# Token rows scattered by slot instead of gathered by token, attention's first units inside the last projection chunk, and an early square-root table

**Trace summary.** One profiled execution on the slowest core, in us unless ns is written; L12 is line 12 of the kernel. 1 busy time (PEld: TensorE's weight loads), 2 busy tenths in 40 slices (PEclk: granted clock), 3 DMA queues, 4 the chain that ended last, 5 costly groups with the idle time before them and its releaser, 6 DMA issues.

```text
span 1241.3 us, 14640 instructions
## 1 busy us (share of the span) xinstructions
PE 1186.5 (96%) x5612; PEld 520.7 (42%) x5612; DVE 275.9 (22%) x816; ACT 206.9 (17%) x482; POOL 83.9 (7%) x125
## 2 busy tenths in 40 slices
PE   8999999999997999999999899989999999999895
PEld 7876533333332333334446556533333333333331
DVE  3424311111110111112233735311111111111113
ACT  1401211111111111111123742211111111111111
POOL 0000100000000000000100430200000000000000
PEclk9999999999998999999999999999999999999999
DMA  9965599999999999999993026699999999999994
GB/s 352 408 266 233 219 426 400 433 436 427 435 426 428 428 430 432 433 419 406 333 306 142 1 96 249 263 429 425 435 428 427 430 431 432 432 431 429 432 418 180
DMA packets 43757, 452.53 MB, mean 365 GB/s; under 512 B 3281, under 2 KB 7441, under 8 KB 25793
## 3 DMA queue, kind: packets, MB, share of 16 engines
q1 hardware_dynamic: 40288, 440.55, 85.7%
q0 software_dynamic: 2704, 9.23, 2.2%
q10 hardware_dynamic: 720, 2.12, 0.4%
HBM read 448.74 MB, written 3.15 MB: 364 GB/s over the span
## 4 chain that ended last, share of the span: by engine, by line
PE 77%; DMA 13%; ACT 4%; DVE 3%; issue 2%; POOL 0%; DVEq 0%; POOLq 0%; SPq 0%; ACTq 0%
PE bank L790 29%; PE bank L801 15%; PE bank L810 8%; DMA ring<-in_l_expert_w_down 6%; DMA ring<-in_l_gate_up 6%; PE bank L549 6%; PE bank L494 4%; PE bank L521 4%; ACT work L1143 2%; PE bank L512 1%; PE bank L879 1%; PE bank L677 1%; DMA work<-x_rows,ints 1%; PE bank L660 1%; PE bank L649 1%
## 5 line engine op out<-in xcount | busy, mean ns | idle before, releaser
L790 PE MATMUL bank<-ring,work 128*64 128x512 f32 x1024 | 455.7, 598 | 14.2 <-DMA ring<-in_l_gate_up 7.2
L791 PE MATMUL bank<-ring,work 128*64 128x512 f32 x1024 | 455.9, 598 | 0.0
L790 PEld LDWEIGHTS bank<-ring,work 128*64 128x64 f32 x1024 | 135.6, 137 | 320.8 <-issue 311.1
L801 PE MATMUL bank<-ring,work 128*64 128x512 f32 x512 | 232.2, 596 | 7.0 <-DVE work L1604 5.1
L802 PE MATMUL bank<-ring,work 128*64 128x512 f32 x512 | 232.3, 597 | 0.0
L1604 DVE TENSOR_TENSOR work<-work,bank 128x256 f32<-128x256 f32 x64 | 27.0, 421 | 616.5 <-ACT work L1135 616.5
L810 PE MATMUL bank<-work 64*128 64x512 f32 x512 | 127.2, 615 | 9.9 <-DVE work L1632 2.1
L791 PEld LDWEIGHTS bank<-ring,work 128*64 128x64 f32 x1024 | 135.5, 137 | 0.0
L801 PEld LDWEIGHTS bank<-ring,work 128*64 128x64 f32 x512 | 69.8, 138 | 152.5 <-issue 146.2
L1139 ACT ACTIVATE work<-bank 128x512 f32<-128x512 f32 x62 | 37.0, 597 | 579.5 <-PE bank L791 579.5
L443 POOL COPY work<-work 128x512 f32 x62 | 38.3, 618 | 793.1 <-PE bank L791 750.5
(11 more groups left out here) (240 smaller groups left out, 745.8 us busy)
## 6 DMA issues: line engine op xcount, KB each, us to landing
ring<-in_l_gate_up SPq DMA_DIRECT2D x60, 4096.0 KB, 24.7
ring<-in_l_expert_w_down SPq DMA_DIRECT2D x64, 2048.0 KB, 26.7
ring<-in_l_w_in SPq DMA_DIRECT2D x9, 2048.0 KB, 19.9
ring<-in_l_gate_up SPq DMA_DIRECT2D x8, 2048.0 KB, 32.2
ring<-in_l_w_out SPq DMA_DIRECT2D x2, 2048.0 KB, 20.8
ring<-in_l_w_out SPq DMA_DIRECT2D x8, 512.0 KB, 15.0
ring<-in_l_w_in SPq DMA_DIRECT2D x4, 512.0 KB, 7.7
work<-in_l_ln_g POOLq DMA_DIRECT2D x4, 512.0 KB, 11.9
```

The costliest lines, as they stand in the source:

```text
L790: mm(bank[4][0:64, :], window[:, k, :], wg[:, k, :], start=(k == 0), stop=(k == KT - 1))
L791: last = mm(bank[4][64:128, :], window[:, k, :], wu[:, k, :], start=(k == 0), stop=(k == KT - 1))
L801: mm(bank[6][0:64, :], hin[:, k, :], wd[:, k, 0:512], start=(k == 0), stop=(k == 3))
```

**Old kernel.**

| | before |
|---|---|
| median of 3 runs | 1243.54 us (1243.21 to 1244.32) |
| profiled execution, its time | 1243.29 us |
| its span in the profile | 1241.3 us |
| TensorE matmul busy | 1186.5 us, 96% |
| VectorE busy | 275.9 us, 22% |
| ScalarE busy | 206.9 us, 17% |
| moved by DMA | 452.53 MB, mean 365 GB/s |

**Task.**

```python
# layer 1 mixer: 16 heads of 64, 4 key/value groups
q, kc, vc, ks, vs, kw, vw, gl = jnp.split(x @ w_in, cuts, axis=-1)
q, kc, ks, kw = [_rope(t, cos, sin) for t in (q, kc, ks, kw)]
kcmp, vcmp = _compress(kc, ...), _compress(vc, ...)
o = g0 * softmax(q kcmp) vcmp + g1 * softmax(q ks[selected]) vs + g2 * softmax(q kw) vw
# each layer
x = _layernorm(DN_ALPHA * x + mixer(x), g1, b1)
x = _layernorm(DN_ALPHA * x + _hier_moe(x), g2, b2)
# _hier_moe: best of 4 groups, then the best 2 of its 8 experts, for each token
order = jnp.argsort(e_flat)              # 512 slots: tokens ordered by expert
ys = (silu(xs @ w_gate[e]) * (xs @ w_up[e])) @ w_down[e]
y = jnp.zeros((T, D)).at[tok_s].add(ys * w_s)
```

**Modification.** Rows: each token's row is scattered from `x_tok` to its two slots of `slot_rows` by four indirect DMAs, two for each tile of tokens, as soon as `slot` is known; then SyncE's queue reads the four blocks of 128 slots with plain DMAs, ahead of expert 3's weights. The store of `x_tok`, the token numbers and the part of `pick` from column 64 on are gone.

Attention: the last projection chunk goes to banks 5 and 7 and is cut into pieces of two to six k steps, between which the first four units run. `kT` and `P` move into a ring slot, which is therefore held until the attention's end; expert 1's gate and up are loaded ahead of expert 0's down. The products with the values begin at unit 11 instead of 9.

Table: in the layernorms behind the experts, ScalarE does one small square root before it waits for the variance.

```diff
-        kT = w_(0, 1024).rearrange("p (a b t) -> p a b t", a=2, b=2)
+        spare = ring[:, (MIX_BASE[1] + 2) % RING, :]
+        kT = spare[:, 0:1024].rearrange("p (a b t) -> p a b t", a=2, b=2)
-        P = w_(10752, 1536).rearrange("p (n s) -> p n s", n=3)
+        P = spare[:, 1024:2560].rearrange("p (n s) -> p n s", n=3)
...
-                for e in range(3):
-                    for k, src in enumerate(expert_srcs(L, e)):
+                for e, k in ([(0, 0), (0, 1), (1, 0)] if L == 0 else [(0, 0), (1, 0), (0, 1)]) + [(1, 1), (2, 0), (2, 1)]:
+                    for src in (expert_srcs(L, e)[k],):
...
+                sp.wait_ge(S["rows_out"], 64 * (L + 1))
+                for i in range(4):
+                    if i == 3:
+                        sp.wait_ge(S["first_ps"], 2 * L + 2)
+                    sp.dma_start(xg[i], slot_rows[L][128 * i:128 * i + 128, :]).then_inc(S[f"rows_in{i}"], 16)
...
+                pool.wait_ge(S["sloti_ready"], L + 1)
                 for t in range(NT):
-                    pool.wait_ge(S[f"x_stored{t}"], 16 * (L + 1))
-                for i in range(4):
-                    pool.wait_ge(S["toks_ready"], 2 * L + i // 2 + 1)
-                    pool.indirect_dma_start(xg[i], None, x_rows[L], bass.IndirectOffsetOnAxis(ap=toks[:, i:i + 1], axis=0)).then_inc(S[f"rows_in{i}"], 16)
+                    for c in range(2):
+                        pool.indirect_dma_start(slot_rows[L], bass.IndirectOffsetOnAxis(ap=sloti[:, c, t:t + 1], axis=0),
+                                                x_tok[:, t, :], None).then_inc(S["rows_out"], 16)
...
+                scores(0)
+                scores(1)
+                compress()
+                project_in(4, 0, range(2, KT))
+                turn(0)
+                project_in(4, 1, range(0, 2))
+                turn(1)
+                project_in(4, 1, range(2, 4))
+                turn(2)
+                pe.wait_ge(S["z1_rope"], 9)
+                turn_q(0, 1, 5)
+                project_in(4, 1, range(4, 6))
+                scores(2)
+                turn(3)
+                project_in(4, 1, range(6, KT))
+                scores(3)
+                scores_c(0)
...
-                def tokens(i):
-                    for t in range(NT):
-                        last = mm(bank[1][:, 128 + i:129 + i], pick[:, t, 128 * i:128 * i + 128], tok[:, t:t + 1],
-                                  start=(t == 0), stop=(t == NT - 1))
-                    if i % 2:
-                        last.then_inc(S["toks_ps"], 1)
-                pe.wait_ge(S["pick_ready"], 2 * L + 2)
-                tokens(0)
-                tokens(1)
...
             def layernorm(q):
                 act.wait_ge(S["consts_loaded"], 16)
+                if q % 2:
+                    fn(exp_warm[:, :], eps, ACT.Sqrt).then_inc(S["act_step"], 1)
...
+                exps(1)
+                exps(2)
+                chunk(4, 0)
+                evac(0)
+                exps(3)
+                evac(1)
+                evac(2)
+                evac_q(0, 1, 5)
+                exps(4)
+                evac(3)
+                chunk(4, 1)
...
+                v.tensor_copy(sloti, slot).then_inc(S["sloti_ready"], 1)
                 picks(0, WIN)
-                picks(WIN, NSLOT)
```

More of the change, by code:

```diff
@@ L82, in program @@
         ints = sb("ints", [128, 136], i32)
-        offi, toks, mxi = ints[0:1, 0:NWIN * NE], ints[:, 128:132], ints[0:1, 132:133]
-        x_rows = [nc.dram_tensor(f"x_rows{L}", (SEQ, D), f32).ap() for L in range(2)]
+        offi, sloti, mxi = ints[0:1, 0:NWIN * NE], ints[:, 128:132].rearrange("p (c t) -> p c t", c=2), ints[0:1, 132:133]
+        slot_rows = [nc.dram_tensor(f"slot_rows{L}", (NSLOT, D), f32).ap() for L in range(2)]
         small = sb("small", [128, 176])
@@ L174, in program @@
             "router_ps gneg_ready gexp_done eneg_ready eexp_done assign_ready pos_ps slot_ready pick_ready "
-            "x_stored0 x_stored1 first_ps first_act first_dve toks_ps toks_ready rows_in0 rows_in1 rows_in2 rows_in3 gather_ps gather_act gather_dve rows_ps rows_evac offs_ready xw_ready gu_done gu_evac turn_done "
+            "first_ps first_act first_dve sloti_ready rows_out rows_in0 rows_in1 rows_in2 rows_in3 gather_ps gather_act gather_dve rows_ps rows_evac offs_ready xw_ready gu_done gu_evac turn_done "
             "silu_done h_ready down_done y_evac sel_ready eq_done sc_out dve_step act_step "
@@ L196, in unit_of @@
             return 1, p // 4, (p % 4,), u
-        SC = [0, 1, 2, 6]
+        SC = [2, 6, 1, 0]
         OB = [5, 7, 5, 7]
-        VALUES_AT = {9: (0,), 10: (1,), 11: (2,), 12: (3,), 13: (4,), 14: (5,), 15: (6,), 16: (7,), 18: (8,), 20: (9,), 22: (10,)}
-        EVAC_AT = {11: 0, 13: 1, 17: 2}
+        VALUES_AT = {11: (0, 1), 12: (2,), 13: (3,), 14: (4,), 15: (5,), 16: (6,), 17: (7,), 18: (8,), 20: (9,), 22: (10,)}
+        EVAC_AT = {12: 0, 14: 1, 18: 2}
         BLOCK_OF = [0, 0, 1, 1] + [2] * 4 + [3] * 4
@@ L321, in _ @@
                             else:
-                                sp.wait_ge(*((S["z1_done"], 2 * m + 2) if m < 5 else
+                                sp.wait_ge(*((S["z1_done"], 2 * m + 2) if m in (0, 1, 3, 4) else
                                              (S["pv_done"], 4) if m < 7 else (S["resid_ps"], 8 + m - 4)))
@@ L542, in mixer1, with project_in @@
             def mixer1():
-                def project_in(c, t):
+                def project_in(c, t, ks=range(KT)):
                     w = unit(MIX_BASE[1] + c)
-                    if c >= 2:
+                    b = (5, 7)[t] if c == 4 else 2 * (c % 2) + t
+                    if c == 4 and ks[0] == 0:
+                        pe.wait_ge(*((S["kT_ready"], 1), (S["vbd_ready"], 2))[t])
+                        if t:
+                            pe.wait_ge(S["kc_evac"], 2)
+                    if c in (2, 3):
                         pe.wait_ge(S["z1_evac"], 2 * (c - 2) + t + 1)
-                    for k in range(KT):
-                        last = mm(bank[2 * (c % 2) + t][:, :], xT1[:, k, 128 * t:128 * t + 128], w[:, k, :],
+                    for k in ks:
+                        last = mm(bank[b][:, :], xT1[:, k, 128 * t:128 * t + 128], w[:, k, :],
                                   start=(k == 0), stop=(k == KT - 1))
-                    last.then_inc(S["z1_done"], 1)
+                    if ks[-1] == KT - 1:
+                        last.then_inc(S["z1_done"], 1)
                 def turn_c(n):
@@ L600, in mixer1 @@
                     last.then_inc(S["kT_ps"], 1)
-                project_in(4, 0)
-                project_in(4, 1)
                 w1 = [unit(MIX_BASE[1] + 5 + n, 16) for n in range(2)]
@@ L615, in mixer1 @@
                     turn_q(t, 0, 2 + t)
+                project_in(4, 0, range(0, 2))
                 pe.wait_ge(S["cmp1_gelu"], 1)
@@ L623, in compress @@
                     pe.wait_ge(S["hc_evac"], 3)
-                    pe.wait_ge(S["kT_ready"], 1)
                     for m in range(2):
-                        mm(bank[5][:, 0:64], w2k[:, m, :], hk[:, m, :], start=(m == 0), stop=(m == 1))
+                        mm(bank[7][:, 0:64], w2k[:, m, :], hk[:, m, :], start=(m == 0), stop=(m == 1))
                     for x in range(2):
                         for m in range(2):
-                            last = mm(bank[5][:, 64 + 64 * x:128 + 64 * x], hx[:, m, x, :], w2v[:, m, :], start=(m == 0), stop=(m == 1))
+                            last = mm(bank[7][:, 64 + 64 * x:128 + 64 * x], hx[:, m, x, :], w2v[:, m, :], start=(m == 0), stop=(m == 1))
                     last.then_inc(S["cmp2_done"], 1)
@@ L634, in scores @@
                     if p == 0:
-                        pe.wait_ge(S["z1_evac"], 10)
                         pe.wait_ge(S["kT_ready"], 2)
                         pe.wait_ge(S["qT_evac"], 1)
+                    if p == 1:
+                        pe.wait_ge(S["z1_evac"], 6)
                     if p == 2:
@@ L656, in turn @@
                     if n < 2:
-                        pe.wait_ge(S["qT_evac"], 4)
+                        pe.wait_ge(*((S["qT_evac"], 2), (S["gl_evac"], 4))[n])
                     pe.wait_ge(S["p_scaled"], n + 1)
@@ L683, in values @@
                         last.then_inc(S["pv_done"], 1)
-                scores(0)
-                scores(1)
-                compress()
-                for t in range(NT):
[L690 to L695, removed]
                 def scores_c(t):
@@ L699, in scores_c @@
                     pe.wait_ge(S["kc_evac"], 2)
+                    pe.wait_ge(S["z1_evac"], 10)
                     for x in range(2):
@@ L704, in scores_c @@
                     last.then_inc(S["sc_cmp"], 1)
-                for n in range(UNITS):
-                    if n == 0:
-                        scores_c(0)
+                scores(0)
[15 more added lines that the diff above has]
+                scores_c(0)
+                for n in range(4, UNITS):
```

(77 more changed lines are left out.)

**Predicted.** The expert loops were taken as bound by streaming weights (DMA share 1.00), each starting when its routing lets it. Savings of 7 (attention) + 2.6 (tables) + 2 (rows) = 11.6 us took 1243.5 to 1232 us, range 1225 to 1238.

**Outcome.** Change in run time: -0.32%.

The change makes the kernel 0.3% faster: 1241.87 us median over 20 runs (1237.79 to 1245.28) against 1243.80 us (1241.46 to 1257.60) for the kernel before, also 20 runs; the ratio of the two is 0.9968, 95% interval 0.9952 to 0.9983, or 2.1 to 6.0 us. (The ratio is close to that of the two means, 1241.6 and 1245.6 us. Three runs of the kernel before, of 1253.88, 1255.36 and 1257.60 us, lift its mean; the two medians differ by only 1.9 us.) The forecast was 1232 us, with a range of 1225 to 1238 us. The profiled execution took 1238.33 us.

What follows compares the result with a forecast made beforehand.

Steps and rivals of the forecast that it cites:

- moving projection chunk 4: Attention: moving the input projection's chunk 4 into the stretch behind it saves 7 us of its 13.74 us of TensorE.
- the idle of TensorE: Attention, two 10 us stretches behind chunk 4: visible TensorE idle of 2.3 + 2.5 = 4.8 us, into which the chunk moves.
- ScalarE and VectorE were nearly full: Same two 10 us attention stretches: ScalarE busy 8.81 and 9.41 us, VectorE 7.46 and 9.07, with more work moving in.
- The tables: Layernorm behind the experts, both layers: loading the square root's table ahead takes 2 x 1.28 = 2.6 us off the chain.
- Rows by slot: Layer 1 routing: scatters and plain reads end 1 us earlier, token products around the first gate and up give 1 more.
- the forecast of no gain: Layer 0 routing: the second pair of gathers waited less, so nothing was counted for rows by slot there.
- Time saved ahead of the second expert loop: Expert loops: each starts when its routing stretch lets it, so time saved before the second should reach the end.
- The feared side: Scatters land 4 us late per layer (8 us), full engines take back the attention's 7 us: 1247 us; slower had chance 0.05.

**Why the forecast of 1232 us was wrong.**

The forecast was a gain of 11.6 us. Measured by the ratio, the change gave about 4 us (interval 2 to 6), of which the two traces put 1.9 us in the changed parts.

**The main cause: the first attention units were moved to a place where TensorE was already full, and the long piece behind it hardly became shorter.** The forecast took 7 us from moving projection chunk 4 (13.74 us of TensorE) in among the first four attention units. Measured, the stretch from the end of chunk 3 to the output projection went from 75.0 to 74.6 us, and the attention part alone gave a ratio of 1.0023 (0.9996 to 1.0050). The dividing point is the compressed branch. Its scores need all heads of q, so the whole of chunk 4. Ahead of them TensorE was busy 27.3 of 27.8 us before and 30.8 of 31.3 us after, at a granted clock of 1.00 in both: the four units moved there made this piece 3.5 us longer. From the scores to the first product with the values it took 21.8 us before and 20.4 us after, and the rest took 25.5 and 22.9 us. (In two other traces of the new order the middle piece took 21.3 us.) So 3.5 us were paid, and 1.4 and some 2.5 us came back.

The chunk covered part of the waits of those units, but leaving work out shows that this was paid for. Without 12 of the chunk's 16 products, 10.3 us of TensorE, the stretch became 9.8 us shorter in the kernel before and 1.0 us in the changed one; without them the new order took 73.6 us and the old one 65.3 us. Both differences overstate it, as TensorE in the shortened changed kernel sat idle and then ran at the lower of its two clocks (granted clock 0.51 from 668 to 672 us, 0.64 from 672 to 676 us). At the higher clock the chain would have been some 4 us shorter. By this estimate, worked out from the same kinds of products at either clock (four transposes take 1.09 or 0.44 us), the cut was worth some 5 us in the changed kernel, so a little under half of the chunk was hidden, and the new order costs some 4 us, which is as much as it hides. Units that had cover already, in the shadow of the compressed branch, were taken out of it to cover the chunk.

**The step that failed: the idle of TensorE was read as room for the chunk.** The forecast counted 2.3 + 2.5 = 4.8 us of idle in the 20 us behind the chunk, and more under the tails of short transposes. That idle lies behind the compressed scores, which can't start until the chunk is done and its half of q rotated and turned. No piece of the chunk can stand there. In the windows from 680 to 700 us TensorE was idle 4.7 us before and 4.6 us after. Part of the cause of the idle is the softmax of the compressed branch on VectorE, which stands ahead of the units' own steps: with it cut out of the changed kernel, TensorE's longest wait for GpSimd fell from 2.3 to 0.8 us and the stretch by 3.2 us, up to 1.5 us of that because the clock no longer fell behind the wait (0.92 and 1.00 over the piece). The forecast's reason for taking 7 and not 13.74 us, that ScalarE and VectorE were nearly full, didn't carry either: after the change they are busy only 7.1 and 7.3 us of the first of these windows, and nothing is shorter.

**The tables: the mechanism was right, the size was not.** Both loads of the square root's table left the chain, as forecast, but 2 x 1.28 us was the wrong price. VectorE's centring of x runs beside the load; the chain moves to it and saves only the rest. From the timeline of VectorE before and of both engines after, at layer 0's root:

```profile
585.09 1.41 DVE L1222 SCALAR_TENSOR_TENSOR x_tok<-bank,mv,work 128x512 f32<-128x512 f32 x2
```
```profile
578.93 1.28 ACT L964 ACT_TABLE_LOAD   x1
581.70 0.29 ACT L971 ACTIVATE sd<-mv,cst 128x1 f32<-128x1 f32 x1 [1.27 <-DVE mv L1229]
581.70 1.41 DVE L1235 SCALAR_TENSOR_TENSOR x_tok<-bank,mv,work 128x512 f32<-128x512 f32 x2
```

Before, the reciprocal on VectorE waited for the load and the root, until 586.76, though the centring had ended near 586.5. Each of the two roots became 0.36 us shorter, 0.7 us in all against the 2.6 us of the forecast. The Trainium skill, "ScalarE: Activation LUTs", section "What ACT_TABLE_LOAD costs", puts a switch at 1283 ns for the load and about 1380 ns more for a drain. The trace agrees with the first (1.28 us); of a drain it shows nothing here, as the load starts at 578.93, 0.02 us after ScalarE's last copy ends, and the next activation starts at 580.22, 0.01 us after the load. The measurement decides.

**Rows by slot: the landing was forecast on the late side, but it was not the limit.** The forecast had the scatters landed at 786 and the last row block at 793, against 793.9 before, and took 2 us. Behind the slots that is 10.1 and 17.1 us. The scatters landed 8.4 us behind them. The last block was there 16.5 us behind them (its read was issued at 781.5 and took 6.7 us) against 18.1 us before. But the chain after the change runs through the third block, and that one came 15.2 us behind the slots against 15.5 us before. Only 0.4 us reached the next experts. The chain of layer 1 after the change:

```profile
776.08 4.05 DMA slot_rows<-x_tok,ints
780.99 5.86 DMA work<-slot_rows
786.89 0.67 PE bank L793 x4
787.59 0.60 ACT work L1139
788.20 1.28 ACT L1148
789.91 0.43 DVE work L1623
790.39 0.64 PE bank L812
```

The third block's copy, silu's table load, the silu and its product with VectorE, 2.8 us, now stand between the rows and the first expert's down product. Before, the last block was still on its way during them. And ScalarE's copy of the third block moved only from 16.2 to 15.9 us behind the slots. With the first expert's transposes put ahead of the third block, the routing became 1.1 us shorter, from 29.25 to 28.2 us. In layer 0 the forecast of no gain held: from the last load ahead of the routing to the fourth load behind it, it took 55.10 us before and 55.05 us after. The third of these, expert 4's gate and up, did come later, 46.95 us against 45.31 us, but the next one had made that up. The Trainium skill, "Perfetto Trace Analysis", section "DMA Instruction — SWDGE (GPSIMD)", says that the profiler's end of such an instruction is that of its descriptors and not of the data. The trace agrees: the last scatter's instruction took 0.96 us on GpSimd, and its data landed 4.05 us after its start, 3.1 us after its end.

**What held.** Time saved ahead of the second expert loop did reach the end: 4.59 us at expert 4's load, 4.49 us at the last scatter. The feared side, slower by two landings in series, did not come.

**What stays open.** The timed gain (about 4 us, 2 to 6) and the 1.9 us that one pair of traces puts in the changed parts meet only at the interval's edge. The two medians, 1.9 us apart, agree with the traces; without the three long runs of the kernel before, of 1253.9 to 1257.6 us, the means are 2.2 us apart. With rows and tables alone the ratio was 0.9974 (0.9954 to 0.9995), so that half carries the gain, but in the traces it has only 0.7 us at the roots and 0.1 to 0.4 us in layer 1's routing. The rest wasn't found in single traces, which differ by 3 us through the first chunk alone. How much of the chunk the change hides at an undisturbed clock rests on an estimate.

**What to carry to other kernels.**

Before moving work into an engine's idle time, ask what that idle waits for: if the wait depends on the very work to be moved, there is no room in it. Moving independent units out of a long chain's shadow to cover something else gained nothing here. Leave out the moved work in both orders (here 9.8 us against 1.0 us, and 65.3 against 73.6 us) to tell the hiding from its price, but read the granted clock first: some 4 us of these differences came from a clock that fell when TensorE had less to do. A load taken out of a chain is worth only what it exceeds its neighbour that runs beside it, here 0.36 of 1.28 us.

**What the runs showed of the hardware that was not expected.**

The first projection chunk of layer 0, equal in every kernel, took 14.05, 15.74, 16.70 or 16.95 us in eight traces (14.05 three times, 15.74 three times, each of the others once), with and without the change. In the windows of 10 to 13 us, TensorE finished 8 products in the kernel before and 16 in the changed one, though the granted clock reads 1.00 in both:

```profile
10.00:13.00 3.00, 3.00 (x8) 2.36 (x7) 1.07 (x7) 0.00 (x0) 0.00 (x0) 1.00 1.05 391
```
```profile
10.00:13.00 3.00, 3.00 (x16) 2.64 (x15) 1.01 (x7) 0.00 (x0) 0.00 (x0) 1.00 1.05 390
```

So TensorE ran at half pace for a few us longer in one of them, and up to 2.9 us between two traces say nothing on a change. In the three traces with 15.74 us the clock column does show it, at 0.73, 0.65 and 0.59 from 7 to 10 us.

Taking work off TensorE made the rest of its work slower. With 12 products left out of the changed kernel it was idle from 666.3 to 669.0 us, and four transposes then took 1.09 us, at a granted clock of 0.50, where the same four take 0.44 us at 1.00.
